# An encoder step on eight cores: other first transfers, and high-weight products ahead of low-weight ones

## The diff under test

The steps are now first all products with the high weights, for both tiles and the three chunks, then those with the low weights. The first step is split by chunk, with a wait for each part. The raw weights have four slots, in a ring of five equal ones, and each of their blocks lies contiguous in memory. The order of the first transfers, of a few operations on ScalarE and VectorE, and of the norm's product (behind the fifth step) differs, and there are 20 warm-up products for 12.

```diff
--- before.py
+++ after.py
@@ -71,12 +71,12 @@
 W_FIRST = CHUNKS[0][1]
 
 HALVES = [(slice(0, HD), slice(HD, P)), (slice(HD, P), slice(0, HD))]
-WARM = 12
+WARM = 20
 QUAD = 32
 MASKS = P + NS + P
 K_NEW_IN = 6
-RAW = 3
-SLOTS = RAW + 2
+SLOTS = 5
+RAW = SLOTS - 1
 
 
 def build(nc, x_tiles, x_rows, x_own, w_kvf, w_blocks, w_outs, small, squares, masks,
@@ -185,18 +185,18 @@
         kn = put("kn", [P, 2, AD], F32)
         keys_end = spot[0]
 
-        w_raw = put("w_raw", [P, RAW, KVF], F32)
         ring_at = spot[0]
-        ring = put("ring", [P, SLOTS - RAW, KD * P], F32)
+        ring = put("ring", [P, SLOTS, KVF], F32)
+        side_at = spot[0]
         spot[0] += 2 * KD * P * 4
 
-        early, _ = region(ring_at + KD * P * 4, spot[0])
+        early, _ = region(ring_at + RAW * KVF * 4, spot[0])
         xr1 = early("xr1", [P, KD * P], F32)
         xo = early("xo", [P, KD, OC], F32)
-        sample_p, _ = region(ring_at + 2 * KD * P * 4, spot[0])
+        sample_p, _ = region(side_at, spot[0])
         p_s = sample_p("p_s", [P, PAST], F32)
         pt_s = sample_p("pt_s", [P, PB, P], F32)
-        o_s = region(ring_at + 2 * KD * P * 4)[0]("o_s", [P, P], F32)
+        o_s = region(side_at)[0]("o_s", [P, P], F32)
         first = spot[0]
 
         put, spot = region(first)
@@ -209,9 +209,9 @@
         xt = put("xt", [P, DM], F32)
         neg_ct = put("neg_ct", [P, SEQ], F32R)
         run = put("run", [P, 2, CJ + PB, NH], F32)
+        p_sn = region(spot[0])[0]("p_sn", [P, NS], F32)
         u_c = put("u_c", [P, PB, NH], F32)
         neg_c = put("neg_c", [P, PB, NH], F32)
-        p_sn = put("p_sn", [P, NS], F32)
         pt_sn = put("pt_sn", [P, P], F32)
         k_out = k_sq
 
@@ -366,8 +366,7 @@
 
         def item(kind, m):
 
-            i = slot(ITEMS.index((kind, m)))
-            return w_raw[:, i, 0:KD * P] if i < RAW else ring[:, i - RAW, :]
+            return ring[:, slot(ITEMS.index((kind, m))), 0:KD * P]
 
         def item_ready(kind, m):
 
@@ -428,16 +427,16 @@
             def load_w(k):
                 if k >= RAW:
                     sp.wait_ge(w_low_made, k - RAW + 1)
-                sp.dma_start(w_raw[:, k % RAW, :], w_kvf[:, k, :]).then_inc(raw_loaded[k % RAW], 16)
+                sp.dma_start(ring[:, k % RAW, :], w_kvf[k]).then_inc(raw_loaded[k % RAW], 16)
 
             def load_item(n):
                 i = slot(n)
                 if n >= SLOTS:
                     sp.wait_ge(*item_spent(n - SLOTS))
-                elif i < RAW:
-                    sp.wait_ge(w_low_made, KD)
-                elif i == RAW + 1:
+                elif i == RAW:
                     sp.wait_ge(x_low_made, 2)
+                else:
+                    sp.wait_ge(w_low_made, KD - RAW + i + 1)
                 sp.dma_start(item(*ITEMS[n]), w_blocks[n]).then_inc(block_loaded[i], 16)
 
             sp.dma_start(small_f[:, :], small).then_inc(small_loaded, 16)
@@ -449,11 +448,10 @@
             load_w(2)
             load_x_part(1, XK, KD, x_loaded[1])
             load_w(3)
+            load_w(4)
             sp.dma_start(xo[:, :, :], x_own).then_inc(xo_loaded, 16)
-            load_w(4)
+            load_w(5)
             sp.dma_start(squares_f[:, :], squares).then_inc(consts_loaded, 16)
-            sp.dma_start(masks_f[:, :], masks).then_inc(consts_loaded, 16)
-            load_w(5)
             load_xt(0)
             load_w(6)
             load_w(7)
@@ -461,9 +459,11 @@
             load_x(2)
             load_xt(1)
             load_item(1)
+            sp.dma_start(masks_f[:, :], masks).then_inc(consts_loaded, 16)
+            load_item(2)
             load_xt(2)
             sp.dma_start(lf[:, NEW + 1:NB, :], cached_lf).then_inc(cache_lf_loaded, 16)
-            for n in range(2, 5):
+            for n in range(3, 5):
                 load_item(n)
             load_x(3)
             load_item(5)
@@ -541,8 +541,11 @@
 
             def w_high(k, c0=0, c1=KVF):
                 act.wait_ge(raw_loaded[k % RAW], 16 * (k // RAW + 1))
-                act.activation(w_hi[:, k, c0:c1], w_raw[:, k % RAW, c0:c1], ACT.Copy, scale=gx[:, k:k + 1]).then_inc(
+                act.activation(w_hi[:, k, c0:c1], ring[:, k % RAW, c0:c1], ACT.Copy, scale=gx[:, k:k + 1]).then_inc(
                     w_high_made if c1 == KVF else w_first_high, 1)
+
+            def w_first(c):
+                w_high(0, *CHUNKS[c])
 
             def tok(p):
 
@@ -603,29 +606,30 @@
             act.wait_ge(consts_made, 1)
             act.activation(warm[:, :], eps_c[:, :], ACT.Sqrt)
             act.wait_ge(small_loaded, 16)
-            w_high(0, 0, W_FIRST)
+            w_first(0)
             x_first(0)
-            w_high(0, W_FIRST, KVF)
+            w_first(1)
             x_first(1)
+            w_first(2)
             w_high(1)
             x_high(0)
             w_high(2)
             x_high(1)
             w_high(3)
+            w_high(4)
             act.wait_ge(xo_loaded, 16)
             act.activation(own_sq, xo[:, :, :], ACT.Square).then_inc(own_squared, 1)
-            w_high(4)
             w_high(5)
+            tok(0)
+            w_high(6)
             act.wait_ge(own_summed, 1)
             act.activation(r_own[:, :], ps[:, 6, 0:OC], ACT.Sqrt, scale=1.0 / DM, bias=eps_c[:, :]).then_inc(own_rooted, 1)
-            tok(0)
-            for k in range(6, KD):
-                w_high(k)
+            w_high(7)
             tok(1)
             square_a(0)
             square_b(0)
+            k_root(0)
             x_high(2)
-            k_root(0)
             take_vf(0)
             square_a(1)
             square_b(1)
@@ -835,9 +839,9 @@
                 dve.tensor_tensor(v[:, 0:XK, 1, :], x_raw(p)[:, 0:XK, :], v[:, 0:XK, 0, :].bitcast(F32), ALU.subtract).then_inc(x_first_low, 1)
 
             def w_lower(k, c0=0, c1=KVF):
-                high, low, n = (w_high_made, w_low_made, k + 1) if c1 == KVF else (w_first_high, w_first_low, 1)
+                high, low, n = (w_high_made, w_low_made, k + 1) if c1 == KVF else (w_first_high, w_first_low, 1 if c0 == 0 else 2)
                 dve.wait_ge(high, n)
-                dve.scalar_tensor_tensor(out=w_lo[:, k, c0:c1], in0=w_raw[:, k % RAW, c0:c1], scalar=gx[:, k:k + 1],
+                dve.scalar_tensor_tensor(out=w_lo[:, k, c0:c1], in0=ring[:, k % RAW, c0:c1], scalar=gx[:, k:k + 1],
                                          in1=w_hi[:, k, c0:c1].bitcast(F32), op0=ALU.mult, op1=ALU.subtract).then_inc(low, 1)
 
             def tok(p):
@@ -929,10 +933,11 @@
 
             dve.memset(eps_c[:, :], EPS).then_inc(consts_made, 1)
             dve.wait_ge(small_loaded, 16)
-            w_lower(0, 0, W_FIRST)
+            w_lower(0, *CHUNKS[0])
             x_first(0)
-            w_lower(0, W_FIRST, KVF)
+            w_lower(0, *CHUNKS[1])
             x_first(1)
+            w_lower(0, *CHUNKS[2])
             w_lower(1)
             x_low(0)
             w_lower(2)
@@ -941,24 +946,23 @@
 
             link(dve.tensor_scalar(gq_new[:, :], gq[:, :], HD ** -0.5, None, ALU.mult))
             dve.tensor_tensor(gq_prompt[:, :], gq_new[:, :], gk[:, :], ALU.mult)
-            for k in range(4, 6):
-                w_lower(k)
+            w_lower(4)
+            w_lower(5)
+            tok(0)
+            w_lower(6)
             dve.wait_ge(own_rooted, 1)
             link(dve.reciprocal(r_own[:, :], r_own[:, :]))
-            own_norm(0, 3)
-            w_lower(6)
-            own_norm(3, KD)
             w_lower(7)
-            tok(0)
+            own_norm(0, KD)
             tok(1)
+            k_sum(0)
+            k_norm(0)
+            x_low(2)
             dve.wait_ge(consts_loaded, 32)
             dve.tensor_copy(ident_b[:, :], ident)
             dve.tensor_copy(future_b[:, :], masks_f[:, 0:P])
             dve.tensor_copy(mask_s_b[:, :], masks_f[:, P:P + NS])
             dve.tensor_copy(sel_s[:, :], masks_f[:, P + NS:MASKS]).then_inc(consts_made, 1)
-            k_sum(0)
-            x_low(2)
-            k_norm(0)
             k_sum(1)
             k_norm(1)
             take_block(0)
@@ -1259,23 +1263,54 @@
             for n in range(WARM):
                 pe.matmul(ps[:, 7, 0:P], ones_f[:, :], ones_f[:, :], start=True, stop=True)
 
-            for k in range(KD):
-                if k:
-                    pe.wait_ge(w_low_made, k + 1)
-                else:
-                    pe.wait_ge(w_first_low, 1)
+            def with_high(p, c, k):
+
+                c0, c1 = CHUNKS[c]
+                x, out = x_view(p), ps[:, chunk_bank(p, c), 0:c1 - c0]
+                if k == 0 and c == 0:
+                    pe.wait_ge(x_first_high, p + 1)
+                pe.matmul(out, x[:, k, 0, :], w_hi[:, k, c0:c1], start=k == 0, stop=False)
+                if k == 0 and c == 0:
+                    pe.wait_ge(x_first_low, p + 1)
+                pe.matmul(out, x[:, k, 1, :], w_hi[:, k, c0:c1], start=False, stop=False)
+
+            def with_low(p, c, k):
+
```

(43 more changed lines are left out.)

## What the kernel has to compute

```python
def mixer_layer(x, norm_g, w_in, b_f, q_g, k_g, conv_w, att_g, conv_g, w_out, ...):
    h = rmsnorm(x, norm_g)
    proj = h @ w_in
    q, k, v, g_a, f_pre, cb, cc, ch, g_c = jnp.split(proj, SPLIT_POINTS, axis=-1)
    q = rmsnorm(q.reshape(b, n, N_HEADS, HEAD_DIM), q_g)
    k = rmsnorm(k.reshape(b, n, N_HEADS, HEAD_DIM), k_g)
    v = v.reshape(b, n, N_HEADS, HEAD_DIM)
    logf = jax.nn.log_sigmoid((f_pre + b_f).astype(jnp.float32))
    ...
    att = fox_attention(...)
    y = sum(conv_w[i] * u_pad[:, i:i + n] for i in range(CONV_W))
    mix = jnp.concatenate([rmsnorm(att, att_g) * jax.nn.silu(g_a),
                           rmsnorm(cb * y, conv_g) * jax.nn.silu(g_c)], axis=-1)
    return x + mix @ w_out, k, v, logf, u_pad[:, -(CONV_W - 1):]
```

## Where the time went without the edit

| | before |
|---|---|
| time, median of 3 runs | 210.15 us (209.9 to 210.4) |
| profiled execution | 210.44 us |
| its span, slowest core (all cores) | 208.6 us (205.8 to 208.6) |
| PE busy | 199.5 us (96%) |
| DVE, ACT, POOL busy | 106.9, 92.8, 14.9 us |
| moved by DMA | 36.76 MB, mean 176 GB/s |
| granted TensorE clock, cores | 0.982 to 0.992 of full |

### Profiler output for the unedited kernel

One profiled execution on the slowest core, in us unless ns is written; L12 is line 12 of the kernel. 1 busy time (PEld: TensorE's weight loads), 2 busy tenths in 40 slices (PEclk: granted clock), 3 DMA queues, 4 the chain that ended last, 5 costly groups with the idle time before them and its releaser, 6 DMA issues.

```text
span 208.6 us, 3886 instructions; the slowest of 8 cores (205.8 to 208.6 us)
## 1 busy us (share of the span) xinstructions
PE 199.5 (96%) x1569; PEld 190.9 (92%) x1569; DVE 106.9 (51%) x260; ACT 92.8 (44%) x171; POOL 14.9 (7%) x34
## 2 busy tenths in 40 slices
PE   8399899899999999999999999999999999999994
PEld 8199799899999999999988999989999889889993
DVE  0382592744518443489542064212466769769542
ACT  2464642754481640343140826403648277535500
POOL 4000600000000000000000000120012000000033
PEclk9759999999999999999999999999999999999999
DMA  5999796599927255341607992139557994000003
GB/s 119 281 270 309 228 246 247 170 284 309 341 71 238 65 199 201 101 152 60 255 38 224 270 358 90 71 108 280 218 165 215 273 332 143 3 0 0 3 0 110
DMA packets 12673, 36.76 MB, mean 176 GB/s; under 512 B 1776, under 2 KB 3952, under 8 KB 12656
## 3 DMA queue, kind: packets, MB, share of 16 engines
q1 hardware_dynamic: 12656, 36.53, 55.7%
HBM read 35.15 MB, written 1.37 MB: 175 GB/s over the span
## 4 chain that ended last, share of the span: by engine, by line
PE 79%; DMA 12%; ACT 3%; DVE 2%; POOL 2%; SPq 1%; issue 1%; POOLq 0%; ACTq 0%
PE ps L1238 20%; PE ps L1197 11%; PE ps L1199 11%; PE ps L1198 11%; PE ps L1483 7%; DMA xo<-in_x_own 4%; DMA xt<-in_x_rows 4%; PE ps L1469 4%; PE ps L1458 4%; DMA xr<-in_x_tiles 3%; PE ps L1228 2%; POOL scratch L787 2%; PE ps L1438 1%; ACT xt L551 1%; PE ps L1347 1%; PE ps L1440 1%
## 5 line engine op out<-in xcount | busy, mean ns | idle before, releaser
L1197 PE MATMUL ps<-w_hi,xh 128*128 128x320 f32 (+1 forms) x192 | 64.5, 336 | 4.4 <-DVE xh L835 3.5
L1198 PE MATMUL ps<-w_lo,xh 128*128 128x320 f32 (+1 forms) x192 | 62.4, 325 | 0.0
L1199 PE MATMUL ps<-w_hi,xh 128*128 128x320 f32 (+1 forms) x192 | 62.3, 324 | 0.0
L1197 PEld LDWEIGHTS ps<-w_hi,xh 128*128 128x128 f32 x192 | 37.0, 193 | 5.7 <-DVE w_lo L840 4.7
L1198 PEld LDWEIGHTS ps<-w_lo,xh 128*128 128x128 f32 x192 | 37.0, 192 | 0.0
L1199 PEld LDWEIGHTS ps<-w_hi,xh 128*128 128x128 f32 x192 | 37.0, 192 | 0.0
L1238 PE MATMUL ps<-ho,w_raw 128*128 128x140 f32 (+1 forms) x224 | 29.0, 282 | 0.0
L1238 PEld LDWEIGHTS ps<-ho,w_raw 128*128 128x128 f32 x224 | 28.2, 189 | 0.0
L1238 PE MATMUL ps<-ho,ring 128*128 128x140 f32 (+1 forms) x160 | 20.5, 283 | 0.0
L1238 PEld LDWEIGHTS ps<-ho,ring 128*128 128x128 f32 x160 | 20.0, 189 | 0.0
L840 DVE SCALAR_TENSOR_TENSOR w_lo<-w_raw,small_f,w_hi 128x1032 fp32r<-128x1032 f32 (+2 forms) x9 | 10.6, 1174 | 15.6 <-ACT w_hi L544 15.5
(11 more groups left out here) (213 smaller groups left out, 270.8 us busy)
## 6 DMA issues: line engine op xcount, KB each, us to landing
w_raw<-in_w_blocks SPq DMA_DIRECT2D x18, 512.0 KB, 7.2
ring<-in_w_blocks SPq DMA_DIRECT2D x14, 512.0 KB, 7.8
w_raw<-in_w_kvf SPq DMA_DIRECT2D x8, 516.0 KB, 7.8
xt<-in_x_rows SPq DMA_DIRECT2D x8, 512.0 KB, 7.1
outs<-in_w_outs SPq DMA_DIRECT2D x8, 512.0 KB, 10.9
xr<-in_x_tiles SPq DMA_DIRECT2D x6, 512.0 KB, 6.5
xr<-in_x_tiles SPq DMA_DIRECT2D x2, 384.0 KB, 8.6
xo<-in_x_own SPq DMA_DIRECT2D x1, 568.0 KB, 9.1
```

The source lines that it names most:

```text
L1197: pe.matmul(out, a_hi, b_hi_, start=first, stop=False)
L1198: pe.matmul(out, a_hi, b_lo_, start=False, stop=False)
L1199: return pe.matmul(out, a_lo, b_hi_, start=False, stop=last)
```

## Forecast, written ahead of the run

TensorE was taken to bound the kernel, busy for 199.5 of 208.6 us. The terms 2.5 + 0.5 + 0.2 + 0.7 - 0.5 + 0.5 = 3.9 us, off 210.15, gave 206.2 us, range 204.8 to 208.4.

## Timing with the edit

Run time stayed within half a per cent, down by 0.49%.

The changed kernel takes 209.23 us (median of 20 runs, 208.31 to 210.36) against 210.38 us for the kernel before (median of 20). The ratio is 0.9951, with a 95% interval of 0.9938 to 0.9963: 1.0 us sooner by the ratio (1.15 us between the two medians), where 3.9 us were forecast. The range of the forecast was 204.8 to 208.4 us.

The account below looks back on a forecast made before the run.

Parts of the forecast that it names:

- The clock: First product steps: 40 warm-up pieces end at 8.7 us, so the TensorE clock should stay up, worth 2.5 us.
- The earlier first product: Start of the first step: the first product starts 0.5 us sooner.
- The wait in the third step: Product steps: a new wait of some 0.5 us for the second tile's activations takes part of the gain back.
- The fourth slot: Weight block 3 is asked for sooner and doesn't stop TensorE; with high-before-low hiding its low part, 0.2 us gained.
- The folded squares: Wait of TensorE for the folded squares: the squares product one step later saves 0.7 us.
- Behind the eight steps: Key normalisation chain: the first token tile is squared earlier, the chain moves forward, and the 0.5 us wait may go.
- High weights first: Product steps: high-before-low hides the low part of weight block 3, in one 0.2 us term with the fourth slot.
- The stage after it: What follows the eight steps: nearly all TensorE, so it should keep the 3.9 us gained.
- The way to the other side: Early DMA at its limit: weights no sooner, TensorE waits each step, clock falls again, 211 us; chance of slower 0.06.

## Review

### Why the prediction was wrong: the clock was counted as time, but arrivals set the pace

**Main cause.** The gain is 1.0 us instead of 3.9 us because the full TensorE clock in the first product steps, counted as 2.5 us of gain, turned into waits for weights and activations. Three measurements show it. With the extra warm-up taken out of the changed kernel, the clock fell again (0.67 and 0.91 in the stretches from 8 to 16 us on the slowest core), and the time was 208.97 us, a ratio to the kernel before of 0.9946, against 0.9951 for the full change. More warm-up alone, in the kernel before, gave 210.61 us against 210.24 us, a ratio of 1.0023 (1.0007 to 1.0038), though the clock stayed up on six of the eight cores only. With both the warm-up and the old product order put back, on another chip, the ratio was still 0.9958 (0.9937 to 0.9978). What was left there is the transfers, small moves on ScalarE and VectorE, and the product for the own rows' norm one step later; the 1.0 us comes from these, and their shares weren't separated.

**The clock (forecast 2.5 us): the mechanism came, the gain didn't.** The warm-up ends at 8.0 us in the mean instead of 5.8 us, close to the first product, and on seven of the eight cores the granted clock is 1.00 (2.4 GHz) from 8 to 16 us; on the slowest core of the kernel before it was 0.50 (1.2 GHz) and 0.64 (part of the stretch at either). The eighth core, with 1.6 us idle behind its warm-up, has 0.87 and 0.70. The first step falls from 5.43 to 3.60 us (mean of the cores), 1.83 of the 2.5 us forecast. I added this to the sum as if TensorE then had work waiting. Before, the slow clock covered time in which weights and activations were still on their way. Put on top of the old transfers, the shorter first step (4.21 us) left the eight steps ending at 35.48 instead of 35.65 us; taken out of the changed kernel, the warm-up made the first step 1.24 us longer and the eight steps end only 0.34 us later. The page "TensorE: Matmul & The Clock Gate" of the Trainium skill says, in Part 1, that this is no boost: an idle array gets half the clock, and activity releases it. By that rule the trace agrees, with 0.50 behind the 3.5 us gap on the slowest core before and 1.00 on the slowest core after, where the gap is 0.7 us; what the clock is worth is another question, and here it was next to nothing.

**The earlier first product (forecast 0.5 us): right in size.** It starts 0.61 us sooner, and that is due to the new order of the products more than to the warm-up: with only the warm-up taken out it still starts at 8.51 us, with only the old order put back at 9.01 us, and with more warm-up in the kernel before at 9.19 us (9.18 before).

**The wait in the third step (forecast 0.5 us): mis-sized.** The third step took 3.93 us instead of 3.00, so 0.93 us were given back, and 0.35 us more in the second. The third step needs weight block 2 and the second tile's activations. In the means, block 2 landed at 13.80 us (13.22 before), ScalarE began its high part at once, and from there the high part, the low part and the second tile's low activations ran in line until 17.2 us, with TensorE ready for the second tile at 16.4 us. The second tile's raw activations had landed at 14.8 us, on every core some 0.1 us before ScalarE was free for them, so they didn't set the wait (though only just); the landing of block 2 and the 3.4 us of making behind it did. On the core read for the forecast, block 2 and the second tile's low activations had been there at 12.45 and 15.8 us, and I hadn't asked what block 3, now asked for at 5.1 instead of 10.3 us, does to the transfers in front of it. Block 3 landed at 16.2 us instead of 16.8 us and the second tile's activations at 14.8 instead of 14.2 us, while the bytes moved by 12 us are the same, 2.42 and 2.40 MB.

**The fourth slot (forecast 0.2 us): it helps, but the forecast was too small and named another way.** I gave it one wait. With it and the other moves of transfers the DMA is kept fed: 6.65 MB have moved by 25 us instead of 6.29 MB, and 8.30 MB by 30 us instead of 7.72 MB. The low part of block 7 is made at 30.2 instead of 32.2 us. With block 3 alone held back to its old moment, in the changed kernel, 8.05 MB had moved by 30 us, and the time was 210.04 us, a ratio of 1.001 (0.9983 to 1.0037). So the early request is needed for the gain. It doesn't act through block 3 itself, whose low part was only 0.2 us later then. Behind it the own rows' activations landed 0.6 us later, and on four cores TensorE waited 0.6 to 1.8 us for the squares made from them; the slowest core of that run had instead a late block 2 and a clock that fell to 0.73. How much of the lost gain goes to each stays open.

**The folded squares (forecast 0.7 us): right in size.** These are the own rows' squared activations, added up on GpSimd for the product of the norm. In the kernel before, five of the eight cores waited 0.5 to 1.0 us for them behind the fourth step; with the product behind the fifth step that wait is gone, and the fourth step is 0.80 us shorter in the mean. Of the 1.88 us by which the eight steps end sooner, 1.16 us are there when the fourth step starts, and 0.80 us come in that step. The product was never moved alone, and it stayed behind the fifth step in every run with the new transfers. So it is not shown that the transfers, rather than this move, bring most of the 1.0 us; only that the move doesn't bring it without the early request of block 3.

**Behind the eight steps (forecast 0.5 us: a wait there may go): the token tile left the chain, and another link took its place.** The wait before the next tile hung on squaring the second token tile's rows, which is done earlier now. The eight steps end 1.88 us sooner, the next tile starts only 1.55 us sooner. It starts at 38.21 us in the mean, just when the third tile's low activations end (38.2 us). They now stand on VectorE behind the key normalisation and the gained keys of the samples, and the chain from the last products to them takes 4.44 us, where the own rows' products take 3.7 us. I had looked at one link, the token tile, and let the 0.5 us go with it.

**High weights first: no gain found.** With the old order put back alone the kernel took 209.40 us, ratio 0.996. The new order hides low weights in the first two steps and adds to the wait in the third; the two nearly cancel.

**The stage after it: right, but for one core.** From the next tile on, both kernels need 164.6 to 164.8 us on 15 of 16 cores: what is gained at 40 us is kept. The slowest core of the changed kernel lost 1.0 us of it to a late weight block at 141 us.

**The way to the other side (211 us: DMA at its limit, a wait in each step, the clock falling again): half right.** The DMA share stayed at 0.95 to 1.00 from 8 to 20 us on the slowest core and arrivals did make waits, but in the first three steps only; from block 3 on the weights landed sooner, and the clock fell on one core of eight.

Open is how the remaining 1.0 us divides between the transfers and the later norm's product, and which of the transfer moves beside block 3 (order, contiguous blocks, earlier token tile) matters. Cutting blocks 4 to 7 to a quarter left step 3 at 3.85 us, so it isn't their bytes that set its wait; making the second tile's low activations ahead of block 2's low part wasn't tried.

### What to carry to other kernels

Before counting a faster engine as time, write down when each of its inputs is ready under the new schedule, and take the larger of the two at every step; a slow stretch that ends just as the next block arrives is worth nothing. When a transfer is asked for sooner, move the landings of its neighbours as well: here the two in front came 0.6 us later, the weight blocks behind it 1.1 to 2.6 us sooner, and the own rows' activations 1.0 us later. A change of several parts is best undone part by part: here the extra warm-up and the new order could be taken out, alone or together, without a loss that the intervals show. A part that stays in every run, here the norm's later product, stays unjudged.

### What the hardware showed that I had not expected

- The bytes that all 16 DMA engines of a core had moved by 12 us were 2.40 to 2.48 MB (mean of the cores) in the five kernels in which I added them up, whether weight block 3 was asked for at 5 or at 10 us; the kernels part only behind that.
- One chip ran the same kernel before in 214.83 us instead of 210.24 us. In the traces taken there the granted clock was 0.81 in stretches in which TensorE was fully busy, and a step of 18 products took 3.35 instead of 2.83 us. The kernel with the old warm-up and product order but the new transfers, run there alone, had a ratio of 0.9958, near the 0.9951 of the full change on a chip without this. The page "TensorE: Matmul & The Clock Gate" of the Trainium skill, in "Seeing it yourself", tells of a current limiter that takes a die to 13/16 of the clock (81.2%) when several of its cores run dense products. The trace of this chip agrees with the level, 0.81; that of the first chip doesn't show it at all, with 1.00 on the slowest core of the kernel before from 16 us on though all eight cores ran, so there the measurement, and not the page, decides.
